# Hybrid RWKV-7 / RG-LRU decoder step: recurrence on an unscaled state, merge columns in thirds, four input buffers, early gate products

## The diff under test

Six edits, most of them mirrored in the planner's entries:

1. The state `Hf` is kept without its chunk's decay factor: VectorE applies the factor of the chunk before in the same instruction that adds the new product, and again in the copy to bf16; ScalarE's scaled copy between two chunks goes, and one scaling `hz` per unit (by ScalarE) stays.
2. `mz` and `my` run over three column ranges of 347, 347 and 346 in place of 512, 512 and 16, with their results in one ring of 8 banks.
3. Four input buffers for passes 0 and 1 (they lie in `hTB`, still unused then); the weight loads wait for input tiles; in these two passes VectorE does the normalising multiplication.
4. In pass 0 the transposes go tile by tile, four k blocks of one tile in one bank, and one VectorE instruction for the four.
5. The two gate products of block j = 0 become steps `me` near the end of the passes; `mz` of j = 1 comes first behind the fence.
6. The sample tile of `fo` writes its four column groups to partitions 0, 32, 64 and 96 of one bank.

```diff
-RINGS = {"z": [0, 1], "m": [3, 4], "p": [2, 5, 6], "c": [7], "mz": [0, 1, 2], "my": [4, 5, 6], "ms": [3, 7]}
+RINGS = {"z": [0, 1], "m": [3, 4], "p": [2, 5, 6], "c": [7], "mg": [0, 1, 2, 3, 4, 5, 6, 7]}
+THIRDS = [slice(0, 347), slice(347, 694), slice(694, 2 * PT + NS)]
 def xstage(p):
+    if p == 0:
+        return [x for t in range(4) for x in [("x", p, t)] + [("xt", p, 4 * t + g) for g in range(4)]]
...
+        if n == 31:
+            for i in range(2):
+                for h in range(3):
+                    op(("me", 0, i, h), "P", 2.38, (("z24", 3), "P"), banks=[("z", 1, 1, [(("me", 0, i, h), "A")])])
+                    op(("me", 0, i, h), "A", 0.37, (("me", 0, i, h), "P"), (of("y", back=1), "P"), table="S")
...
+    rows += [(32.2 + i * 0.1 + h / 32, ("me", 0, i, h)) for i in range(2) for h in range(3)]
...
     plan.add("fence")
+    for i in range(2):
+        plan.add("mz", 1, i)
     for j in range(16):
-        for st in (("mz", j, 0), ("mz", j, 1), ("my", j, 0), ("my", j, 1)):
-            plan.add(*st)
+        for k in ("mz", "my") if j > 1 else ("my",):
+            for i in range(2):
+                plan.add(k, j, i)
...
-    XT1 = ARENA[:, lru0:lru0 + D]
+    XT = [hflat[:, i * D:(i + 1) * D] for i in range(4)] + [XT0]
...
-        for k in range(4):
-            load(k)
+        pool.wait_ge(s("ld_x1"), 16)
+        load(0)
+        pool.wait_ge(s("ld_x2"), 16)
+        load(1)
+        load(2)
+        pool.wait_ge(s("ld_x3"), 16)
...
# TensorE: transposes of pass 0, early gates, gates, outputs, sample tile
                 for t in range(4):
-                    i = pe.transpose(pv_[:, t * 128:(t + 1) * 128], xn[:, t, kk * 128:(kk + 1) * 128], ident_b[:])
+                    a, b = (kk // 4, kk % 4 * 4 + t) if p == 0 else (t, kk)
+                    i = pe.transpose(pv_[:, t * 128:(t + 1) * 128], xn[:, a, b * 128:(b + 1) * 128], ident_b[:])
...
+            elif k == "me":
+                wt = ready(st[:3]) if st[3] == 0 else wslot(plan.block[st[:3]])
+                c = THIRDS[st[3]]
+                pe.wait_ge(*room(st))
+                for kc in range(16):
+                    i = pe.matmul(ps(st)[:, 0:c.stop - c.start], lhsT=wt[:, kc, :], rhs=hTB[:, kc, c], start=(kc == 0),
+                                  stop=(kc == 15))
+                i.then_inc(fill(st), 1)
             elif k == "mz":
                 wt = ready(st)
-                for h in range(2):
+                for h, c in enumerate(THIRDS):
                     pe.wait_ge(*room(st, h))
                     for kc in range(16):
-                        i = pe.matmul(ps(st, h)[:, 0:PT], lhsT=wt[:, kc, :], rhs=hTB[:, kc, cols(h)], start=(kc == 0),
-                                      stop=(kc == 15))
+                        i = pe.matmul(ps(st, h)[:, 0:c.stop - c.start], lhsT=wt[:, kc, :], rhs=hTB[:, kc, c],
+                                      start=(kc == 0), stop=(kc == 15))
                     i.then_inc(fill(st, h), 1)
-                samples(st, 2, wt, hTB)
...
+                if t == 8:
+                    pe.wait_ge(*room(st))
+                    for j in range(16):
...
+                        for cg in range(4):
+                            i = pe.matmul(ps(st)[cg * 32:cg * 32 + NS, 0:512], lhsT=MT[:, j, t * 128:t * 128 + NS],
+                                          rhs=w[:, cg * 512:(cg + 1) * 512], start=(j == 0), stop=(j == 15))
+                    i.then_inc(fill(st), 1)
+                    continue
...
# ScalarE
-                act.activation(out=HD[0][:], in_=Hf[:, hp, :], func=AF.Identity, scale=DLtP[n % 3][:, 0:1]).then_inc(
-                    s("hd"), 1)
-            elif k == "h" and st[3] < 7:
-                hp, ch = st[2:]
-                act.wait_ge(s("hf"), 7 * n + ch + 1)
-                act.activation(out=HD[(ch + 1) % 2][:], in_=Hf[:, hp, :], func=AF.Identity,
-                               scale=DLtP[n % 3][:, ch + 1:ch + 2]).then_inc(s("hd"), 1)
+            elif k == "hz":
+                hp = st[2]
+                act.wait_ge(*emptied(("g", p, hp)))
+                act.activation(out=Hf[:, hp, :], in_=Hf[:, hp, :], func=AF.Identity,
+                               scale=DLtP[n % 3][:, 7:8]).then_inc(s("hz"), 1)
...
# VectorE
+            elif k == "x" and p < 2:
+                t, xi = st[2], num(*st)
+                dve.wait_ge(s("xr"), xi + 1)
+                dve.tensor_scalar(out=xn[:, t, :], in0=XT[t], scalar1=rstd[:, xi:xi + 1], scalar2=None,
+                                  op0=ALU.mult).then_inc(s("xn"), 1)
...
-                dve.wait_ge(s("hd"), 8 * n + ch + 1)
...
-                dve.scalar_tensor_tensor(out=Hf[:, hp, :], in0=x, scalar=DLtP[n % 3][:, ch:ch + 1], in1=HD[ch % 2][:],
-                                         op0=ALU.mult, op1=ALU.add).then_inc(s("hf") if ch < 7 else empty(("g", p, hp)), 1)
+                    i = dve.tensor_tensor(out=Hf[:, hp, :], in0=x, in1=Hf[:, hp, :], op=ALU.add)
+                else:
+                    i = dve.scalar_tensor_tensor(out=Hf[:, hp, :], in0=Hf[:, hp, :], scalar=DLtP[n % 3][:, ch - 1:ch],
+                                                 in1=x, op0=ALU.mult, op1=ALU.add)
+                i.then_inc(s("hf") if ch < 7 else empty(("g", p, hp)), 1)
                 if ch < 7:
                     dve.wait_ge(s("hf"), 7 * n + ch + 1)
-                    dve.tensor_copy(out=HB[:, ch + 1, :], in_=Hf[:, hp, :]).then_inc(s("hb"), 1)
+                    dve.tensor_scalar(out=HB[:, ch + 1, :], in0=Hf[:, hp, :], scalar1=DLtP[n % 3][:, ch:ch + 1],
+                                      scalar2=None, op0=ALU.mult).then_inc(s("hb"), 1)
```

More of the change, by code:

```diff
@@ L87, in add @@
         if k in ("mz", "my"):
-            self.take(st, k, 2)
-            self.take(st, "ms")
+            self.take(st, "mg", 3)
             if k == "mz":
@@ L92, in add @@
         elif k == "ot":
-            self.take(st, "ms")
+            self.take(st, "mg")
         elif k == "fo":
-            for cg in range(4):
+            for cg in range(1 if st[1] == 8 else 4):
                 self.fix(st, self.num[st] % 2 * 4 + cg)
@@ L115, in lane @@
     first, last = LANES[name + str(unit(n)[0] // 2)]
-    w = [0 if st[0] in ("sh", "rs", "lc", "lo") else WEIGHT.get(st[0], 1) for st in steps]
+    w = [0 if st[0] in ("sh", "rs", "lc", "lo", "hz") else WEIGHT.get(st[0], 1) for st in steps]
     out, done, mid = [], 0, first
@@ L148, in unit_steps @@
         "ta": [("ta", p, hp, 0), ("ta", p, hp, 1)], "pp": [("pp", p, hp)],
-        "h": [("h0", p, hp), ("g", p, hp)] + [("h", p, hp, ch) for ch in range(NCH)],
+        "h": [("h0", p, hp), ("g", p, hp)] + [("h", p, hp, ch) for ch in range(NCH)] + [("hz", p, hp)],
         "lz": quarters("lz", p, hp) + [("lc", p, hp)], "lb": [("lb", p, hp)], "lc": [("lgate", p, hp)], "la": [("la", p, hp)], "lh": [("lh", p, hp)]}
@@ L292, in worklist @@
         if p == 2:
-            op(of("h0"), "D", 0.17, (("h", 1, hp, 7), "D"))
-        op(of("h0"), "A", 0.4, (of("h", 7, back=1), "D"), (of("h0"), "D"), (of("b2"), "A"), chain_done)
+            op(of("h0"), "D", 0.17, (("hz", 1, hp), "A"))
+        op(of("h0"), "A", 0.15, (of("h0"), "D"), chain_done, (("hz", p - 1, hp), "A"))
+        op(of("hz"), "A", 0.25, (of("h", 7), "D"))
         for ch in range(NCH):
@@ L607, in build @@
     HBP = [blocks((NCH + 1) * 128, NCH + 1, 64) for _ in range(2)]
-    HD = [carve(64 * 4) for _ in range(2)]
+    GTE = [[x.bitcast(F32)[:, o:o + 347] for x, o in g] for g in (
+        ((TOKP[0].rearrange("p w c l -> p (w c l)"), 0), (TOKP[0].rearrange("p w c l -> p (w c l)"), 384),
+         (ARP[0].rearrange("p c l -> p (c l)"), 0)),
+        [(x[0].rearrange("p w c l -> p (w c l)"), 0) for x in (MSKP, MSBP, TAUP)])]
     STIN = [ARENA[0:NS, states + o:states + o + w] for o, w in ((0, SHW), (SHW, 3072), (SHW + 3072, 1024))]
@@ L613, in build, with gates @@
     WOB = [[blocks(2048, 8, 128) for _ in range(2)] for _ in range(2)]
-    GT = [[carve(PT * 4) for _ in range(2)] + [carve(NS * 4)] for _ in range(2)]
+    GT = [[carve(347 * 4)[:, 0:c.stop - c.start] for c in THIRDS] for _ in range(2)]
+    def gates(j, i, h):
+        return GT[i][h] if j else GTE[i][h][:, 0:THIRDS[h].stop - THIRDS[h].start]
     STG = [carve(PT * 4) for _ in range(2)]
@@ L735, in program_pool @@
         pool.dma_start(out=maskY[64:128, :], in_=maskY[0:64, :]).then_inc(s("masksY"), 16)
-        for k in range(4, NW):
+        for k in range(3, NW):
             load(k)
@@ L813, in program_sp @@
                 b, c = xload[st]
[L814 to L818, removed]
-                else:
[L820 to L825, removed]
+                if p:
+                    sp.wait_ge(s("xn"), t + 1 if p == 1 else num("x", p, t))
+                if t < 4:
+                    sp.dma_start(out=XT[b], in_=xrows[p][t * 128:(t + 1) * 128, :]).then_inc(s("ld_x%d" % b), 16)
+                else:
```

(88 more changed lines are left out.)

64 lines of the change are left out of this document (31 added, 33 removed).

## The computation

```python
h = rmsnorm(x, norm_g)
z = h @ w_in                                   # D_MODEL 2048 -> 10368 columns
z_sh, z_rg, z_lx, z_lg, z_m = split(z)         # shift part, two gates, LRU input, merge gates (2 x 2048)
# RWKV-7, per head (16 heads of 64), state S [value, key]
#   S_t = S_{t-1} diag(decay_t) + (S_{t-1} a_t) b_t^T + v_t k_t^T ;  y_t = S_t r_t
o_r = groupnorm(y) ... * silu(z_rg)            # width 1024
y_r = o_r @ w_out_rwkv                         # 1024 -> 2048
# RG-LRU:  h_t = a_t h_{t-1} + sqrt(1-a_t^2) (i_t x_t)
o_g = hseq * silu(z_lg)                        # width 1024
y_g = o_g @ w_out_lru                          # 1024 -> 2048
merged = sigmoid(m_r) * y_r + sigmoid(m_g) * y_g
out = x + merged @ w_out                       # 2048 -> 2048
y = rmsnorm(out, final_norm_g)
```

## The kernel as it stood

| | |
|---|---|
| median of 3 runs | 2043.49 us (2041.72 to 2045.99) |
| profiled execution | 2041.01 us, span of the slowest core 2039.8 us |
| spans of the 8 cores | 2021.3 to 2039.8 us |
| granted clock, mean of the cores | 0.967 to 0.976 of full speed |
| TensorE busy | 1805.8 us (89%) |
| VectorE busy | 1223.2 us (60%) |
| ScalarE busy | 1055.7 us (52%) |
| DMA, first 20 us and next 20 us | 182 and 232 GB/s |
| first matmul of the shared block (L962) | at 47.83 us |
| ScalarE scaled copies of the state (L1369) | 224 x 351 ns, 78.7 us |
| VectorE update of the state (L1700) | 256 x 278 ns; idle before it 55.7 us for TensorE L1129, 36.9 us for ScalarE L1369 |
| merge starts, last projection starts | 1545.98 us, 1906.40 us |

### Profiler output for the unedited kernel

The page is one execution under the profiler, slowest core; times in us unless marked ns, Lnnn a source line. Parts: engine busy times, 40 slices in busy tenths (PEclk is TensorE's granted clock), DMA queues, the critical chain, the costliest instruction groups (busy, mean ns, idle before and its releaser), DMA issues.

```text
span 2039.8 us, 62158 instructions; the slowest of 8 cores (2021.3 to 2039.8 us)
## 1 busy us (share of the span) xinstructions
PE 1805.8 (89%) x23562; PEld 954.2 (47%) x23562; DVE 1223.2 (60%) x2516; ACT 1055.7 (52%) x1979; POOL 167.0 (8%) x213
## 2 busy tenths in 40 slices
PE   3698989898899988888888888888788999999998
PEld 1344555455455544444444444445444444444443
DVE  1365877687677879596877868696862222222233
ACT  3578868886866765565646565656441101111122
POOL 1000000000000001010100101010211111110000
PEclk7899999999999999899999989999999999999999
DMA  9213211321022022113031312212214566654342
GB/s 207 73 23 95 54 25 25 84 34 34 15 42 44 13 43 43 33 22 64 13 64 22 54 33 43 44 32 44 40 36 78 91 102 100 95 85 64 99 165 106
DMA packets 65865, 121.57 MB, mean 60 GB/s; under 512 B 39973, under 2 KB 40206, under 8 KB 62302
## 3 DMA queue, kind: packets, MB, share of 16 engines
q0 software_dynamic: 24512, 72.91, 22.6%
q1 hardware_dynamic: 41070, 44.70, 7.2%
HBM read 177.10 MB, written 13.47 MB: 93 GB/s over the span
## 4 chain that ended last, share of the span: by engine, by line
PE 54%; DVE 19%; issue 14%; ACT 9%; DMA 2%; DVEq 1%; ACTq 0%; POOL 0%; SPq 0%; POOLq 0%
PE pb L1178 11%; PE pb L973 11%; PE pb L1211 6%; PE pb L1189 5%; PE pb L905 3%; PE pb L925 2%; DVE s_ARENA L1676 2%; DVE s_ARENA L1786 2%; PE pb L1056 2%; PE pb L898 1%; PE pb L1075 1%; PE pb L1062 1%; DVE s_ARENA L1814 1%; DMA s_ARENA<-xprev 1%; PE pb L1036 1%
## 5 line engine op out<-in xcount | busy, mean ns | idle before, releaser
L973 PE MATMUL pb<-s_hTB,s_WB 128*128 128x512 bf16 x1536 | 389.4, 386 | 4.0 <-issue 3.2
L1178 PE MATMUL pb<-s_hTB,s_WB 128*128 128x512 bf16 x1024 | 227.9, 381 | 3.0 <-DVEq L1527 3.0
L1842 DVE TENSOR_TENSOR s_ARENA<-pb,s_ARENA 128x512 f32<-128x512 f32 (+1 forms) x96 | 48.3, 517 | 275.0 <-PE pb L1189 275.0
L973 PE MATMUL pb<-s_HA,s_WB 128*128 128x512 bf16 x768 | 198.3, 385 | 0.1
L1464 ACT ACTIVATE s_ARENA<-pb 128x512 f32<-128x512 f32 (+1 forms) x96 | 40.6, 458 | 304.1 <-PE pb L1178 304.0
L973 PEld LDWEIGHTS pb<-s_hTB,s_WB 128*128 128x128 bf16 x1536 | 130.1, 98 | 145.0 <-issue 18.6
L925 PE MATMUL pb<-s_segmask,s_ident_b 128*128 128x512 bf16 x603 | 167.9, 408 | 23.9 <-ACT s_ARENA L1287 9.4
L704 POOL DMA_DIRECT2D s_WB<-w_in x106 | 57.1, 540 | 1315.4 <-PE pb L898 730.4
L1178 PEld LDWEIGHTS pb<-s_hTB,s_WB 128*128 128x128 bf16 x1024 | 99.1, 98 | 118.5 <-issue 5.8
L1339 ACT CAST s_ARENA<-pb 128x512 bf16<-128x512 f32 x192 | 110.0, 579 | 85.7 <-PE pb L1057 85.3
L1676 DVE CAST s_ARENA<-pb 128x512 bf16<-128x512 f32 x160 | 109.7, 686 | 56.7 <-PE pb L1075 56.4
(11 more groups left out here) (259 smaller groups left out, 3617.7 us busy)
## 6 DMA issues: line engine op xcount, KB each, us to landing
s_WB<-w_in POOLq DMA_DIRECT2D x106, 512.0 KB, 5.8
s_ARENA<-xprev SPq DMA_DIRECT2D x8, 1024.0 KB, 11.4
s_ARENA<-xown SPq DMA_DIRECT2D x8, 1024.0 KB, 5.5
s_hTB<-xown SPq DMA_DIRECT2D x8, 1024.0 KB, 4.9
yp<-s_hTB SPq DMA_DIRECT2D x16, 512.0 KB, 2.7
s_ARENA<-wout POOLq DMA_DIRECT2D x11, 512.0 KB, 6.4
s_ARENA<-swkv SPq DMA_DIRECT2D x8, 512.0 KB, 5.0
o_wkvs<-s_ARENA SPq DMA_DIRECT2D x8, 512.0 KB, 4.1
```

Of the source, the lines that this page charges most:

```text
L973: i = pe.matmul(ps(key)[:, 0:PT], lhsT=wt[:, kc, :], rhs=HT[p // 2][:, kc, cols(p)], start=(kc == 0), stop=(kc == 15))
L1178: i = pe.matmul(ps(st, h)[:, 0:PT], lhsT=wt[:, kc, :], rhs=hTB[:, kc, cols(h)], start=(kc == 0), stop=(kc == 15))
```

## Expected

Bound by TensorE in merge and last projection, input loads and ScalarE in the first 80 us, between them a planned order with brief TensorE waits, mostly for VectorE; 17 + 10 + 12 + 9 + 12 = 60 us gives 1983 us (1960 to 2008).

## Measured

New time over old: 0.9685, so faster.

The changed kernel took 1983.9 us against 2043.7 us before, a ratio of 0.9685 with a 95% interval of 0.9637 to 0.9734. The profiled execution took 1984.08 us; the spans of its cores go from 1960.4 to 1982.7 us and their granted clocks from 0.955 to 0.974. Executions in which one die ran at a much lower clock are left out of all ratios, which compare means, and of the medians given for the experiments.

What follows compares the result with a forecast made beforehand.

Steps and rivals of the forecast that it cites:

- the start: Kernel start: four loads at once and later weights bring first transposes some 15 us forward, pass 1 some 20; 17 us taken.
- the merge in thirds: Merge, gate and output products: three column ranges save 0.84 us a block, 13 us in all; 10 if extra matmuls cost something.
- the early gate products: End of the passes: the first block's two gates (14 us) move into TensorE's gaps and filler matmuls, saving 12 us.
- the sample tile: Last projection: its 64 matmuls, 13.9 us, should overlap on four column groups and save about 9 us.
- the recurrence: Passes' state update: 79 us of ScalarE work and VectorE's 37 us of waits go; 12 us taken.
- The way to the other side: Passes: the new plan comes out worse and loses 5%, ending at about 2055 us; chance of slower 0.04.

## Looking back

### Why the prediction was right in its sum, and wrong in two of its terms

The kernel became 60 us faster (2043.7 to 1983.9 us), and 60 us were forecast as 17 for the start, 10 for the merge in thirds, 12 for the early gate products, 9 for the sample tile and 12 for the recurrence. No single edit makes the 60 us; the largest share, about 20 us, comes from the state that is kept unscaled. Two of the five terms were off, by some 8 and some 7 us, in opposite directions. That the sum came out at 60 all the same is luck.

- **The largest cause is the unscaled state**, which was sized too small. Forecast: 12 us, since TensorE waits most for VectorE elsewhere. Put alone into the kernel before, it brought 19 us by the medians (2041.0 to 2022.3) and 16 us by the ratio of the means; with the old recurrence put back into the changed kernel, that took 19 us longer by the medians (1983.9 to 2002.6) and 26 us by the ratios. The new recurrence alone took 20.3 us out of the stretch between the first and the last chunk product (1371.0 to 1350.7 us) and moved no other by more than 3 us. What went is VectorE's wait for ScalarE's scaled copy in each chunk (36.9 us on the slowest core) and 79 us of work from ScalarE, which runs its list in order. With ScalarE's copies put back into the changed kernel but not waited for, that stretch was 14 us longer than without them and 14 us shorter than with the old recurrence, so both seem to count; the shares aren't settled, as another order of the same steps moved it by 6 us. The step that failed was to take 12 us because the largest single wait of TensorE, 39.0 us for VectorE, lies elsewhere. The gain shows mostly in filler matmuls, which the plan puts into TensorE's longer gaps and which count as busy: with the unscaled state alone they fell from 131.7 to 109.9 us in that stretch (mean of the cores), and TensorE's time without a matmul only from 170.2 to 163.4 us. The busy share of 89% had hidden those gaps.
- **The early gate products** were forecast at 12 us and brought about 5 us. They took 13.8 us out of the merge, and the tail ahead of it was 9.2 us longer for them; with them back behind the fence the whole kernel took 1981.3 us against 1983.9 us, so the scatter of the whole times hides what is left of the gain. The step that failed was to count gaps and fillers in the tail as free time. Those gaps are part of a chain: the sample states go from GpSimd to TensorE to VectorE in small steps, and 96 matmuls in three blocks, 15.0 us, stood in TensorE's list among and ahead of these steps.
- **The start** was forecast at 17 us. With the old start put back the kernel took 1997.0 us, 13 us more by the medians and 20 us more in the mean of the cores. The first matmul of the shared weight block, which follows the first transposes, came forward by 17.1 us on the slowest cores (47.8 to 30.7 us), as expected, but the transposes of pass 1 by 14.5 us (81.1 to 66.6 us) and not by 20. That the DMA engines were at their limit with 182 to 232 GB/s was wrong too: they moved 238 and 260 GB/s after. LoRA weights that are issued only when the fourth tile has landed kept TensorE 10.6 us, and in the new start a part of the cores ran at 0.81 of the full clock between 53 and 219 us; the span of those cores is 14 us longer than that of the others. In the one execution in which no core's mean clock was under 0.971 the kernel took 1970.6 us.
- **Thirds** were forecast at 10 us, as 13 less something for half again as many matmuls. With thirds, and with the early gate products back in it, the merge took 348.9 us in place of 360.2, 11.3 us less. There are no more matmuls than before: a gate product was 32 of 512 columns and 16 of 16 columns and is 48 of up to 347. 147.5 ns for 347 columns is 0.425 ns a column, against 6.92 us / (32 x 512) = 0.422 ns before. What went is the 16-column matmuls at 0.39 us / 16 = 24 ns each.
- **The sample tile** was forecast at 9 us: 13.9 us became 3.63 us, 10.3 us less. Four matmuls, one to each group of 32 output partitions, take 227 ns where one had taken 217 ns. The Trainium skill, TensorE: Matmul & The Clock Gate, Part 3, states that small matmuls at different tile positions run concurrently in the array, with a measured speedup of 2.38 for three column tiles; the trace agrees that they overlap, with 13.9 / 3.63 = 3.8 for four.
- The way to the other side, a worse order of the passes that loses 5%, wasn't taken. One changed number of the planner made the stretch of the chunk products 6 us longer; other orders weren't tried.

### What to carry to other kernels

Where engines run planned lists in order, don't price the removal of a small step in a serial chain by one wait: look at the wait of its reader, at its own engine's time, and at the gaps and fillers that the plan puts around the chain. None of them is the price by itself; here a wait of 37 us and 79 us of work were worth about 20 us. Before work is moved into an idle stretch, read the chain of that stretch: matmuls put between the links of a latency-bound chain can delay the next link; here 14 us of them made the stretch 9 us longer. When a start is reordered, follow each small constant that the first unit needs, since the last one to land can take the place of the wait that was removed, and compare cores as well as medians.

### What the hardware showed that was not expected

The granted clock of TensorE took a value that is neither half nor full: 0.81 on core 1 without a break from 95 to 150 us (0.81 of 2.4 GHz is 1.95 GHz), while core 3 of the same die had a mean of 0.97 over that stretch; TensorE was busy for 53.16 and 50.09 us of its 55. It came in pairs of cores, from 53 to 56 us until 213 to 219 us. It differed from execution to execution, as the cores' mean clocks tell, and appeared in profiles of the new start alone. In that start TensorE is busy for 10.6 to 11.5 us of the first 20 instead of 6.7 to 8.2, but so it is on the cores that kept the full clock, so this alone doesn't tell them apart. The Trainium skill, TensorE: Matmul & The Clock Gate, Part 1, states a limiter at 13/16 of the clock for a whole die once three of its cores run dense matmuls. The value agrees with that, and the condition doesn't: in the changed kernel it held two cores of each die and left the other two alone, and in the merge, from 1560 to 1850 us, TensorE was 99% to 100% busy on all 8 cores and every one of them was at 1.00. Why pairs, and why only in the first 220 us, wasn't tried and stays open.
